# A hybrid encoder layer on eight cores: the order of the first loads, and products of zeros ahead of the first transposes

### Which function is being tuned?

```python
def layer_norm(x, g, b):
    xf = x.astype(jnp.float32)
    mu = jnp.mean(xf, axis=-1, keepdims=True)
    var = jnp.mean(jnp.square(xf - mu), axis=-1, keepdims=True)
    return ((xf - mu) * lax.rsqrt(var + LN_EPS) * g + b).astype(x.dtype)
...
    h = layer_norm(x, ln_in_g, ln_in_b)
...
    proj = jnp.einsum('bld,de->ble', h, w_in)          # D_MODEL 1024
    u, q, k, v, f_raw, z, xbc, dt_raw = jnp.split(proj, SPLIT_POINTS, axis=-1)
```

### What was edited?

The identity is the first load of ScalarE's queue instead of the third. TensorE runs three products of zeros once the buffers are cleared, and three more once the first tile's statistics are done, ahead of its wait for the constants. Row tile 2 is loaded behind weight units 3 to 7 instead of ahead of them, and row tile 3 is issued behind group 2 instead of group 0. VectorE takes tile 2's statistics behind group 3 instead of ahead of the groups, its norm and tile 3's statistics behind group 4 instead of group 0, and tile 3's norm behind group 5 instead of group 3.

```diff
@@ sync
         x_load(1)
         for n in range(3):
             w_load(sp, n)
-        x_load(2)
         for n in range(3, 8):
             w_load(sp, n)
+        x_load(2)
@@ tensor
+        def keep_busy(n):
+
+            for _ in range(n):
+                pe.matmul(bank(2)[:, 0:SSD_W], state[0][:, 0:P], state[0][:, :], start=True, stop=True)
+
         def first_transposes():
 
+            pe.wait_ge(zeros_done, 2)
+            keep_busy(3)
+            pe.wait_ge(moments, 1)
+            keep_busy(3)
             pe.wait_ge(ident_in, 64)
@@ scalar
+        act.dma_start(ident, t["c_square"][:, 0, :]).then_inc(ident_in, 16)
         for n, name in enumerate(("ln_in_g", "ln_in_b")):
             act.dma_start(norm_rows[n * KT:(n + 1) * KT, :], t[name].rearrange("(b p) -> b p", p=P)).then_inc(ident_in, 16)
-        act.dma_start(ident, t["c_square"][:, 0, :]).then_inc(ident_in, 16)
...
-                if s == 0 and pos in (0, 5):
-                    next_rows(3 if pos == 0 else 4)
+                if s == 0 and pos in (2, 5):
+                    next_rows(3 if pos == 2 else 4)
@@ vector
         for s in range(SLABS):
-            if s == 0:
-                norm_moments(TPS)
-            elif s < OWN:
+            if 0 < s < OWN:
                 norm_a(TPS * (s + 1))
...
-                if s == 0 and pos == 0:
+                if s == 0 and pos == 3:
+                    norm_moments(TPS)
+                if s == 0 and pos == 4:
                     plain_norm(TPS)
                     norm_moments(TPS + 1)
-                elif s < OWN and pos == 0:
+                if 0 < s < OWN and pos == 0:
                     norm_b(TPS * (s + 1))
                     norm_a(TPS * (s + 1) + 1)
...
-                if s == 0 and pos == 3:
+                if s == 0 and pos == 5:
                     plain_norm(TPS + 1)
-                elif s < OWN and pos == 3:
+                if 0 < s < OWN and pos == 3:
                     norm_b(TPS * (s + 1) + 1)
```

### Where does the old version spend its time?

The page is one execution under the profiler, slowest core; times in us unless marked ns, Lnnn a source line. Parts: engine busy times, 40 slices in busy tenths (PEclk is TensorE's granted clock), DMA queues, the critical chain, the costliest instruction groups (busy, mean ns, idle before and its releaser), DMA issues.

```text
span 743.8 us, 12450 instructions; the slowest of 8 cores (731.0 to 743.8 us)
## 1 busy us (share of the span) xinstructions
PE 701.5 (94%) x5117; PEld 673.5 (91%) x5117; DVE 466.5 (63%) x928; ACT 273.3 (37%) x438; POOL 33.7 (5%) x55
## 2 busy tenths in 40 slices
PE   3899999999999999999899999999799999999994
PEld 2899999999999999998778888889699999999993
DVE  6877666666666772465565877686846655565435
ACT  4455151515151515234233333435543334433320
POOL 1100000000000000020210000000000000000003
PEclk9999999999999999999889999999799999999997
DMA  8862222221214012325775556865147455554401
GB/s 218 214 196 82 82 62 78 65 72 50 78 44 125 12 46 72 101 63 163 159 158 121 96 112 123 197 258 171 59 145 253 171 178 187 196 177 171 170 1 59
DMA packets 67577, 92.65 MB, mean 125 GB/s; under 512 B 34400, under 2 KB 57208, under 8 KB 61632
## 3 DMA queue, kind: packets, MB, share of 16 engines
q1 hardware_dynamic: 65248, 84.69, 40.1%
q10 hardware_dynamic: 2272, 7.16, 3.1%
HBM read 76.72 MB, written 13.15 MB: 121 GB/s over the span
## 4 chain that ended last, share of the span: by engine, by line
PE 82%; DVE 7%; DMA 4%; ACT 3%; issue 2%; POOL 0%; POOLq 0%; SPq 0%; ACTq 0%; DVEq 0%
PE psum L843 21%; PE psum L844 21%; PE psum L845 21%; PE psum L1010 5%; PE psum L926 2%; PE psum L991 2%; PE psum L812 2%; PE psum L992 1%; DMA real<-in_c_real 1%; DMA xb<-in_x_win 1%; PE psum L890 1%; PE psum L909 1%; PE psum L901 1%; DMA kB<-c_lo_rows 1%; PE psum L1159 1%
## 5 line engine op out<-in xcount | busy, mean ns | idle before, releaser
L1961 DVE TENSOR_TENSOR s_lo<-s_raw,s_hi 128x2048 fp32r<-128x2048 f32 x37 | 84.8, 2292 | 73.7 <-ACT s_hi L1475 73.5
L1475 ACT ACTIVATE s_hi<-s_raw 128x2048 fp32r<-128x2048 f32 x35 | 67.1, 1916 | 113.8 <-PE psum L845 113.8
L843 PE MATMUL psum<-h_hi,s_hi 128*128 128x264 f32 x352 | 101.2, 288 | 0.0
L844 PE MATMUL psum<-h_lo,s_hi 128*128 128x264 f32 x352 | 101.0, 287 | 0.0
L845 PE MATMUL psum<-h_hi,s_lo 128*128 128x264 f32 x352 | 100.6, 286 | 0.0
L843 PE MATMUL psum<-hT_hi,wx_hi 128*128 128x256 f32 (+1 forms) x320 | 94.0, 294 | 1.5 <-DVE hT_lo L1761 0.8
L845 PE MATMUL psum<-hT_hi,wx_lo 128*128 128x256 f32 (+1 forms) x320 | 91.9, 287 | 0.0
L844 PE MATMUL psum<-hT_lo,wx_hi 128*128 128x256 f32 (+1 forms) x320 | 91.9, 287 | 0.0
L843 PE MATMUL psum<-hT_hi,wk_hi 128*128 128x256 f32 (+2 forms) x248 | 74.3, 299 | 0.7 <-DVE wk_lo L1583 0.7
L845 PE MATMUL psum<-hT_hi,wk_lo 128*128 128x256 f32 (+2 forms) x248 | 72.5, 292 | 0.0
L844 PE MATMUL psum<-hT_lo,wk_hi 128*128 128x256 f32 (+2 forms) x248 | 72.5, 292 | 0.0
(11 more groups left out here) (282 smaller groups left out, 1552.1 us busy)
## 6 DMA issues: line engine op xcount, KB each, us to landing
s_raw<-in_w_stream SPq DMA_DIRECT2D x37, 1024.0 KB, 5.0
xb<-in_x_win ACTq DMA_DIRECT2D x13, 512.0 KB, 3.8
w_raw<-in_w_ch SPq DMA_DIRECT2D x10, 512.0 KB, 4.2
kB<-k_hi_ch SPq DMA_DIRECT2D x6, 592.0 KB
kA<-k_hi_ch SPq DMA_DIRECT2D x6, 592.0 KB, 6.8
kA<-k_lo_ch SPq DMA_DIRECT2D x6, 592.0 KB, 9.1
v_heads<-v_stage SPq DMA_DIRECT2D x16, 192.0 KB, 2.3
k_hi_ch<-kst_hi SPq DMA_DIRECT2D x8, 384.0 KB, 2.6
```

Of the source, the lines that this page charges most:

```text
L843: pe.matmul(out, lhs[0], rhs[0], start=first, stop=False)
L844: pe.matmul(out, lhs[0], rhs[1], start=False, stop=False)
L1475: a.activation(s_hi[u % HR][:, :, :], s_raw[u % RR][:, :, :], ACT.Copy).then_inc(s_hi_done, 1)
L1961: v.tensor_tensor(s_lo[u % HR][:, :, :], s_raw[u % RR][:, :, :], raw_view(s_hi[u % HR][:, :, :]), ALU.subtract).then_inc(s_lo_done, 1)
```

### What were the times without the change?

| | |
|---|---|
| time of three runs | 747.36, 749.94, 760.86 us (median 749.94) |
| profiled execution | 745.56 us, span of its slowest core 743.8 us |
| spans of all cores | 731.0 to 743.8 us, granted clock 0.973 to 0.987 |
| TensorE busy | 701.5 us (94%) |
| VectorE, ScalarE busy | 466.5 us (63%), 273.3 us (37%) |
| TensorE's waits in the first 100 us | 10.8 us for `real`, 2.3 us for `wv_lo`, 1.0 and 0.8 us for `hT_lo`, 0.5 us for `wx_lo` |

### What did the forecast say?

TensorE, busy 94% of the span, was taken as the bound, through its early waits and low clock. 2.2 + 2.0 + 0.2 - 0.6 = 3.8 us gained; with one high run in the median before, 745.0 us was expected, between 740.0 and 750.0.

### Faster or slower?

Faster: a run takes 1.1% less time than it did.

| | before | after |
|---|---|---|
| median of six runs | 748.23 us | 737.73 us |
| profiled execution, its slowest core | 745.56 us, 743.8 us | 736.91 us, 735.1 us |
| spans of the eight cores in it | 731.0 to 743.8 us | 733.1 to 735.1 us |
| TensorE busy on the slowest core | 701.5 us | 703.3 us |

The ratio is 0.9885, with a 95% interval of 0.9852 to 0.9918.

The account below looks back on a forecast made before the run.

Parts of the forecast that it names:

- TensorE carries them to the end: Whole kernel: the 3.8 us summed from the start, first value group and key-weight norms stays gained until the end.
- 2.2 us for the wait: First value group: TensorE's wait until 34.84 us for the value weights' low parts goes away, 2.2 us gained.
- 2.0 us for the low clock: First value group, 34.84 to 39 us: the slow matmuls after the wait go away, 2.0 us gained.
- What held the value weights: Before the first value group: VectorE held by row tile 3's statistics; tiles 2 and 3 ahead, about 4 us of transfers.
- 0.2 us for the start: First transposes: a warmer clock gives back at most about 0.4 us, zeros might end late; 0.2 us gain counted.
- 0.6 us lost to VectorE's norms among the key weights: Key-weight splits: VectorE norms both row tiles between them, 0.8 us more work there, counted as 0.6 us lost.
- The rival forecast: Key groups and second transposes: late second-slab row tiles cause waits and low clock, 4 us lost, about 753 us; no separate chance.

### Why was the prediction wrong?

The forecast was 745.0 us, between 740.0 and 750.0: a gain of 3.8 us, made up of terms in the first 45 us of the kernel: a wait and a low clock at the first value group, the start, and VectorE's norms at the key groups. The direction was right; 737.73 us lies outside the range, and the gain of 10.5 us between the medians (1.15% by the ratio, 0.8 to 1.5) is over twice the forecast.

**The main cause.** The kernel's time is that of its slowest of eight cores. Before the change some core ended over 5 us above the median core in 29 of 48 executions (46 of 384 cores); with the new order of loads and norms none did in 5 executions (0 of 40 cores), nor in 24 more of three variants that keep VectorE's new order and tile 3's later load (0 of 192 cores). The three such cores in the traces fell behind in two steps. Between 30 and 39 us TensorE waited 2.3 to 2.9 us for the low parts of the value weights, and its clock then fell from 2.4 to 1.2 GHz for a stretch. At about 357 us these cores were 5.6 to 6.2 us behind their neighbours. Their DMA engines then moved nothing for 2 us behind the issue of the first key load, the last of the first attention queries landed 6.2 to 6.7 us after its issue instead of 3.0 to 4.0, TensorE waited 3.5 to 3.9 us for it, and its clock fell once more. They ended at 741.8 to 743.8 us where the median core was at 734 to 735. Of the gain in the mean time, 743.8 - 737.7 = 6.1 us, the median core accounts for 1.4 us (735.3 to 733.9) and the distance of the slowest core from it for 4.7 us (6.7 to 2.0). How large the gain is hangs on how often a core falls behind: against the other nine executions of the kernel before, with a mean of 740.9 us, it is 3.2 us.

**The step that failed: the sum stopped at the first groups.** The forecast took its terms from the slowest core and said that TensorE carries them to the end. It put at nothing what else set this core apart: another 3.7 us of wait from 359 us on and then half clock until past 369 us. Of the 8.7 us by which the core became shorter, 2.65 lie before the end of the first value group, 3.2 between it and the first attention product and 2.8 behind that product. The profile before had shown it: core 5 stood 6.5 us above the next core. A forecast made on the slowest core must ask why it is the slowest.

**That the second loss follows the first** is in part shown and in part argued. Shown is that it went away together with the first, and that lateness alone does not bring it: with TensorE of every core made later by six products of zeros, on top of the change, the kernel took 741.58 us, 3.9 us more, and no core stood out. It is also shown that the first loss is not enough: in all traces of kernels with the old order nine cores had the low clock at 33 to 42 us, and only the three that were 5.6 us or more behind their neighbour then waited 3.5 us or more at 360 us; the other six ended at 732.6 to 737.3 us. Not decided is whether the wait or the fall of the clock matters more. With the wait partly filled by products of zeros the clock did not fall there and the kernel took 739.87 us, but 2 of 56 cores were behind, and the kernel before, run once more without any change, took 740.59 us with 3 of 72. That it is the distance to the neighbour that makes the loads slow fits all 64 cores traced but rests on three, and why it would is not shown. The Trainium skill's page "HBM Reference", under "Specifications (TRN2)", says that two cores share one domain's bandwidth of about 716 GB/s. The pairing of the slow cores agrees with a shared resource, but in their own times the slow cores' windows of 3 us read up to 246 GB/s and their neighbours' up to 224, well under that figure together, and ahead of that the late cores' own engines moved 0 GB/s for 2 us. So bandwidth alone does not explain it.

**2.2 us for the wait and 2.0 us for the low clock** at the first value group were sized about right. On the slowest core the 24 products of the value group took 5.8 us before from first to last start and 4.2 after, 1.6 us less, and the group started 1.1 us sooner although its first rows had landed 1.1 us later. The last low part of the value weights, forecast to end at 32.3 us, ended at 33.6, and the group began at 33.75 without a wait. On the other cores the wait had been 1.1 to 2.0 us, and only one other had the low clock. The Trainium skill's page "TensorE: Matmul & The Clock Gate", in its Part 1, says that the array runs at 1.2 GHz unless activity releases the gate; the windows agree, with 0.56 behind the 2.28 us wait, 0.50 behind the 3.7 us one and 1.00 ahead of both, and with 12 matmuls in 3 us against 22. But a wait of that length did not always bring the low clock: on other cores with the old order 2.1, 2.2, 2.3 and 2.6 us of wait at this place left it at 1.00, and 1.9 us once did not.

**What held the value weights** was named only in part. The forecast blamed VectorE's wait for row tile 3, and the transfers of tiles 2 and 3. VectorE was indeed free at 30.95 us, but ScalarE had finished the first high part only at 29.83 + 1.09 = 30.92, since the weights themselves landed at 29.83. So on that core VectorE's old order held the splits by no more than 0.03 us, and the transfers ahead of the weights are what mattered. With tile 2's load put back ahead of the weights the kernel took 738.08 us, so tile 2 counted for little: by the median of the eight cores the splits of the value weights started at 26.6 us, against 25.8 with the whole change and 28.2 before. The rest of that shift goes with tile 3's later load. Tile 3's load and VectorE's order were never changed one without the other, so neither has a measured time of its own.

**0.2 us for the start**, for the products of zeros ahead of the first transposes, was a small term, and no gain shows for it. The zeros did raise the speed of the transposes (14 in 1.75 us instead of 3.25), but the second batch ended at about 13 us and held them. Without the zeros the kernel took 737.93 us, and with the zeros and the early load of the identity alone 745.86 us, a ratio of 1.0009 to the kernel before.

**0.6 us lost to VectorE's norms among the key weights** came true: all cores of the kernel after have 0.7 us of new waiting of TensorE for tile 3's norm at the second transposes.

**The rival forecast**, rows of the second slab so late that 4 us are lost in the key groups and the second transposes, did not come: that 0.7 us wait is all there is.

### What carries over to other kernels?

Look at the spans of all cores before adding up terms on one: if one core stands out, the time is set by an event and not by a sum, and the question is what the change does to that event. A loss early on can come back larger later: of the 8.7 us that the slowest core lost here, only 2.65 lay at the place of the change. Look whether a late stall goes away with the first one before working on it by itself. When loads share a stretch, put what the next group needs ahead of rows that are wanted later, even where the queue that carries them is another.

### What did the runs show of the hardware?

The last load of the first attention queries, 80 KB, at the same place of the program, took 3.0 to 4.0 us on 60 of 64 traced cores, 5.3 on one, and 6.2 to 6.7 on the three that ran 5.6 to 6.2 us behind their neighbour; a core that was as late in its own time, but only 2.6 us behind its neighbour, had 3.4 us. On those three cores alone the DMA engines moved nothing for 2 us behind the issue of the first key load of this row of loads. A 2.1 us wait of TensorE right behind 2.1 us of products of zeros left the clock at 1.00, while on the slowest core before 2.28 us of wait behind dense products was followed by a window at 0.56. The length of the wait does not settle it: on other cores 2.6 us left the clock at 1.00, and 1.9 us was followed by a window at 0.61. And code that is the same gave times from 738.0 to 748.7 us, with a mean of 743.8 in one set of executions and 740.9 in another: a kernel of that kind needs more executions than three before a difference of 1% is believed.
